# Seven half-size products instead of eight in the first matrix product of an MLP over 512 tokens

## The chip, the cores and the metric

The program runs on one core of one Trainium2 chip, in float32 throughout. The metric is the time of one execution on the device in microseconds, median of the runs shown. The engines are TensorE (matrix products and transposes; PE, and PEld for its weight loads), VectorE (DVE), ScalarE (ACT), GpSimd (POOL, which here only issues DMAs) and SyncE (SP, which issues the stream of weight loads). Each takes its own instructions in order, and they wait for each other on semaphores. TensorE writes to eight PSUM banks of 128 partitions x 512 float32.

## The reference, cut to what matters

Two blocks of two layers each on 256 latent tokens of width 1024. The change is in layer 0 of the first block, which also carries 256 context tokens. Its MLP, called MLP0 here, is

```python
def squared_relu_mlp(h, w1, w2):
    return jnp.square(jax.nn.relu(h @ w1)) @ w2
...
        x = x + mod_l[:, 5] * squared_relu_mlp(h_l, mlp_w1[l], mlp_w2[l])
        if need_ctx:
            ...
            xc = xc + mod_c[5] * squared_relu_mlp(h_c, mlp_w1[l], mlp_w2[l])
```

with w1 of 1024 x 4096 and w2 of 4096 x 1024. Layer 1 of the same block mixes tokens with S5, a state-space scan. Its tables depend on parameters alone, so the kernel builds them during MLP0: step sizes and discretised parameters, powers, "levels", and then for each of eight blocks of groups the matrices called ends, from-state and lags.

## The kernel before, in words

Each engine has one long method list, and the order of the work on it is written out by hand. Weights come through a ring of six slots of 1 MB (128 x 2048 float32); SP loads them in a fixed list (`sync_stream`, issue at L312) and waits for `weights_used`, which TensorE counts up with the first matmul of a tile (`mm`, L222, where all products are recorded). `tile_begins` (L213) waits for a slot and arms that count; `tile_opens` (L3144) waits without arming it.

**Banks.** VectorE and ScalarE each count what they have drained (`vector_released`, `scalar_released`). When TensorE hands a bank to an engine it notes the count at which the bank is free again (`hand`, `freed`, L110 to L118), and waits for that count before it writes there again. As the counts run in the order of the handing, a bank is free only when all that was handed over before it is drained too.

**MLP0** (`tensor_mlp0` L845, `vector_mlp0` L901) goes in two halves of 2048 hidden columns. Its hidden values lie in `big` as `h1T`, 16 f tiles of 128 x 512 (256 latents, then 256 context tokens), and its input in `h_columns` (`hT`, 8 chunks of the 1024 channels x 512 tokens). In the first product, each f tile takes eight matmuls of 512 columns into one of six banks in turn (`mlp0_bank`), and VectorE takes the relu from PSUM and then the square (L906, L908). A tile of w1 serves two f tiles. In the second product each half of the output columns (s = 0, 1) takes four tiles of w2 (parts 0 to 3); in each part the four blocks of 128 tokens (t = 0 to 3) get four matmuls of 512 columns, in one bank for each t. In half 0 VectorE adds the result to the rows (L939, L941), in half 1 it also norms them and TensorE turns them (`vector_rows_normed` L771, `tensor_turn_normed` L720). The waits for four hidden tiles at the start of each part of s = 0 are on `hidden_tiles`.

**What is placed beside it.** In half 0 the first product carries on TensorE two gates (L625, transposes into banks 6 and 7), `tensor_s5_turn_a` after f = 4, which waits for 36 S5 loads that POOL issues from the start of MLP0 on (L1813), and four `tensor_s5_turn_c`. VectorE's share is `vector_norm_scales` after f = 0, `vector_s5_turned_a` and `_c`, `vector_s5_parameters` (L1884 to L1973, with ScalarE's exponentials and sines L2026 in between) after f = 9, `vector_s5_powers` (L1976 to L2003) after f = 12 and `vector_s5_levels` (L2006) after f = 14. The second product of half 0 carries the S5 blocks 0 to 3, the first product of half 1 blocks 4 to 7: VectorE builds ends (`vector_s5_ends`, L2050 to L2058 of `s5_product` and the copy L2065) and from-state (the same, and the copy L2073); TensorE turns the ends (`tensor_s5_ends`, L2084, four steps into banks 6 and 7) and multiplies the lags (`tensor_s5_lags`, L2088); ScalarE copies both out (`scalar_s5_build`, L2115); POOL stores them with 34 DMAs a block (`pool_s5_store`, L2137). In half 1 ends of block 4 + f // 4 are built by VectorE after f = 0, 4, 8, 12 and turned by TensorE after the f tiles 2 and 3 behind; from-state is built after f = 2, 6, 10, 14, and its lags stand after the next f tile 4, 8, 12 and, for block 7, after the first t of the second product.

**The form that the change takes** is in use elsewhere: the feed-forward of the second block (`tensor_ffn` L2717, `vector_ffn` L2838) multiplies a unit of two tiles by seven products with sums of weights (L2822, 1024 elements) and sums of PSUM quarters (L2856, 256 columns), and turns four blocks of its hidden rows (L2734) in each unit.

The constants and semaphores that the change moves: `lag`, `lengths`, `raw`, `rope_mla`, `rope_ret`, `gains`, `lgr`, `dec`, `dlen` have buffers of their own, all used before MLP0, and `scalar_gamma` and `vector_gamma` (L1242, L1257) wait on five semaphores.

## Time and profile before

| | |
|---|---|
| median of three runs | 2465.72 us (2463.5 to 2465.96) |
| the profiled execution's own time | 2466.3 us |
| its span from first to last instruction | 2464.3 us |
| mean granted TensorE clock | 0.974 of full |
| TensorE, VectorE, ScalarE, GpSimd busy | 94%, 54%, 17%, 8% of the span |
| MLP0, first product of half 0 | 417.5 to 535.5 us |
| second product of half 0 | 535.5 to 660.9 us |
| first product of half 1 | 660.9 to 782.7 us |

The span is what the rows are counted in; what lies around it is 2 us. A stage belongs to whichever engine is busy all through it. The idle time in square brackets on a row is that of the engine just before it, with what ended it. Two records in the profile stand for one float32 matmul of the code, so an f tile has 16. A record's own duration overlaps the next one's, so a rate is read from start to start. A row of a stretch gives its length, then busy time and records of PE, PEld, DVE, ACT and POOL, then the granted clock, the DMA share and GB/s.

### The profile page before, as it was taken

The page shows a single profiled execution, that of the slowest core. Times are in us where ns is not written, and L with a number is a line of the kernel's source. Part 1 is how long each engine was busy: PE and PEld are TensorE (multiplying, and loading weights), DVE is VectorE, ACT ScalarE, POOL GpSimd, SP SyncE. Part 2 cuts the span into 40 slices and gives each one's busy share as a digit, 9 for nine tenths or more (in the row PEclk, how much of TensorE's full clock was granted, in tenths as well). Part 3 has the DMA queues.
Part 4 walks back from the last instruction along what each step waited for, and adds up shares of the span by engine and source line. Part 5 has one row for each costly group of instructions (what it writes and reads, how often), then busy time and mean ns, then how long its engine had stood idle before and what let it go on. Part 6 is the DMA issues. An engine that isn't in the chain of part 4 may idle for free.

```text
span 2464.3 us, 27851 instructions
## 1 busy us (share of the span) xinstructions
PE 2321.7 (94%) x10818; PEld 1515.9 (62%) x10818; DVE 1324.3 (54%) x2569; ACT 423.3 (17%) x933; POOL 205.5 (8%) x396
## 2 busy tenths in 40 slices
PE   7999889999999976899999999889999999988998
PEld 3445554444444443468678866658867876656885
DVE  2136743286464039134548763358767775147775
ACT  2122532001011025210001101321101110132110
POOL 1000001205546020000001000000000000000000
PEclk9999999999999986999999999999999999999999
DMA  7546303324444239534556554325455554614543
GB/s 279 203 151 236 137 18 83 90 69 154 154 150 156 88 100 378 168 123 141 160 194 193 154 169 128 128 86 185 152 165 173 166 159 146 187 35 154 169 139 102
DMA packets 253506, 371.05 MB, mean 151 GB/s; under 512 B 24838, under 2 KB 182016, under 8 KB 248640
## 3 DMA queue, kind: packets, MB, share of 16 engines
q1 hardware_dynamic: 235856, 332.30, 41.6%
q0 software_dynamic: 16752, 36.44, 4.6%
q8 instruction: 87, 1.43, 0.2%
q10 hardware_dynamic: 768, 0.53, 0.1%
q14 instruction: 43, 0.35, 0.0%
HBM read 345.10 MB, written 22.02 MB: 149 GB/s over the span
## 4 chain that ended last, share of the span: by engine, by line
PE 82%; DVE 11%; issue 2%; ACT 2%; DMA 1%; POOL 1%; SPq 0%; DVEq 0%; ACTq 0%; POOLq 0%
PE banks L222 73%; DMA weights<-in_ada_w 1%; PE banks L2734 1%; PE banks L3346 1%; PE banks L1381 1%; PE banks L447 1%; DVE big L2822 1%; PE banks L2084 1%; POOL big L1828 1%; PE banks L3332 0%; PE banks L2497 0%; PE banks L1059 0%; PE banks L1415 0%; DVE normed_rows L1682 0%; DVE big L2809 0%
## 5 line engine op out<-in xcount | busy, mean ns | idle before, releaser
L222 PE MATMUL banks<-weights,big 128*128 128x256 f32 (+4 forms) x2128 | 576.9, 442 | 11.3 <-DVE big L1073 9.4
L222 PE MATMUL banks<-weights,h_columns 128*128 128x256 f32 (+4 forms) x1664 | 537.5, 478 | 13.7 <-issue 5.5
L222 PEld LDWEIGHTS banks<-weights,big 128*128 128x128 f32 (+2 forms) x2128 | 339.9, 185 | 207.6 <-issue 139.1
L222 PEld LDWEIGHTS banks<-weights,h_columns 128*128 128x128 f32 x1664 | 317.0, 193 | 212.5 <-issue 154.2
L222 PE MATMUL banks<-h_columns,weights 128*128 128x512 f32 (+1 forms) x1024 | 338.9, 491 | 4.2 <-ACTq L2522 2.4
L222 PEld LDWEIGHTS banks<-h_columns,weights 128*128 128x128 f32 x1024 | 195.6, 193 | 133.7 <-issue 115.0
L222 PE MATMUL banks<-big 128*128 128x256 f32 x1040 | 235.6, 383 | 15.2 <-DVE big L2809 8.2
L222 PEld LDWEIGHTS banks<-big 128*128 128x128 f32 x1040 | 199.5, 192 | 44.8 <-issue 8.9
L2856 DVE TENSOR_TENSOR big<-banks,big 128x256 f32<-128x256 f32 x308 | 130.2, 423 | 91.5 <-PE banks L222 85.9
L2150 POOL DMA_DIRECT2D s_inside<-kernel_lags x256 | 127.4, 506 | 42.9 <-ACT statistics L2134 40.6
L222 PE MATMUL banks<-normed_rows,big 128*128 128x384 f32 (+2 forms) x384 | 119.7, 447 | 2.8 <-issue 1.9
L2644 DVE TENSOR_TENSOR normed_rows<-weights 128x384 f32<-128x384 f32 x120 | 67.0, 558 | 100.9 <-PE banks L222 98.5
L2897 POOL DMA_DIRECT2D row_vectors<-in_ln_g x6 | 3.3, 544 | 1313.5 <-DVE statistics L2944 947.5
L2822 DVE TENSOR_TENSOR big<-weights 128x1024 f32<-128x1024 f32 x87 | 106.6, 1225 | 3.0
L2822 DVE TENSOR_TENSOR big<-weights,big 128x1024 f32<-128x1024 f32 x86 | 105.3, 1225 | 2.9
L222 PEld LDWEIGHTS banks<-normed_rows,big 128*128 128x128 f32 (+1 forms) x384 | 62.5, 177 | 44.4 <-issue 3.4
L222 PE MATMUL banks<-big,h_columns 128*128 128x256 f32 x352 | 83.3, 379 | 0.0
L222 PE MATMUL banks<-weights,silu_c 128*32 128x512 f32 x384 | 58.6, 721 | 24.5 <-DMA weights<-in_ada_w 21.6
L760 DVE TENSOR_TENSOR normed_rows<-banks,row_vectors 128x512 f32<-128x512 f32 x16 | 11.1, 692 | 125.4 <-PE banks L222 125.2
L906 DVE TENSOR_SCALAR normed_rows<-banks 128x512 f32<-128x512 f32 x32 | 22.1, 692 | 101.2 <-PE banks L222 100.7
L2644 DVE TENSOR_TENSOR normed_rows<-weights,normed_rows 128x384 f32<-128x384 f32 x120 | 67.0, 558 | 4.2
L1073 DVE COPY big<-banks 128x512 f32<-128x512 f32 (+5 forms) x50 | 31.4, 629 | 70.1 <-PE banks L222 59.2
(482 smaller groups left out, 2255.1 us busy)
## 6 DMA issues: line engine op xcount, KB each, us to landing
weights<-in_mlp_w SPq DMA_DIRECT2D x52, 1024.0 KB, 5.4
weights<-in_ada_w SPq DMA_DIRECT2D x48, 1024.0 KB, 8.6
weights<-in_ffn_w_gate SPq DMA_DIRECT2D x44, 1024.0 KB, 5.4
weights<-in_ffn_w_up SPq DMA_DIRECT2D x44, 1024.0 KB, 5.5
weights<-in_ffn_w_down SPq DMA_DIRECT2D x48, 768.0 KB, 4.3
weights<-in_w_out SPq DMA_DIRECT2D x12, 1024.0 KB, 6.1
weights<-in_mlp_w SPq DMA_DIRECT2D x16, 768.0 KB, 4.4
weights<-in_w_in SPq DMA_DIRECT2D x16, 768.0 KB, 4.4
```

The costliest lines, as they stand in the source:

```text
L222: ins = T.engine.matmul(out, lhsT, rhs, start=start, stop=stop)
L447: ins = T.engine.matmul(self.ps[:, bank, 2 * j:2 * j + 2], self.ada_rows[:, n % 2 if buffer is None else buffer, j * P:(j + 1) * P], self. ...
L1073: return (lane.engine.copy if lane.name == "scalar" else lane.engine.tensor_copy)(out, in_)
L1381: ins = e.matmul(self.ps[:, n % 2, c0:TOK], self.qkT[0:QK, h % 2, 0, t * P:(t + 1) * P], self.qkT[0:QK, h % 2, 1, c0:TOK], start=True, sto ...
L1828: e.dma_start(self.b_bar[half, c, q::4, :], src).then_inc(s, 16)
L2084: ins = T.engine.transpose(self.ps[:, b, j * P:(j + 1) * P], self.ends_t[:, c, g, :], self.ident[:, :])
L2150: e.dma_start(dst, src).then_inc(self.sem("inside_stored"), 16)
L2644: V.engine.tensor_tensor(out, in0, in1, ALU.subtract).then_inc(self.sem("down_sums"), 1)
L2734: ins = T.engine.transpose(self.ps[:, 7, o:o + P], self.hidden_rows[:, t, f * P:(f + 1) * P], self.ident[:, :])
L2822: V.engine.tensor_tensor(out, in0, in1, ALU.subtract).then_inc(self.sem("weight_sums"), 1)
L2856: e.tensor_tensor(out, self.ps[:, b, 0:256], other, ALU.add).then_inc(self.sem(name), 1)
L3346: ins = e.matmul(out, self.zT[:, h0 + j, t * P:(t + 1) * P], self.zT[:, 12 + g:16:2, 0:keys], start=True, stop=True)
```

## The change

The first product of MLP0 is computed by seven products of quarters (a Strassen-Winograd form) instead of eight. The quarters are those of the input channels (0 to 3, 4 to 7), of the tokens (latents, context) and of two f tiles, which form a pair; there are eight pairs in a half. A product is four matmuls of 256 columns into half a bank. Pair p uses three banks, a, b, c = 0, 1, 2 or 3, 4, 5. VectorE makes four sums of tokens once and four sums of weights a pair, and adds the products up by seven sums of a PSUM half bank; it makes the weight sums of pair p + 2 after the sums of p. ScalarE copies the first product out, and relu and square go to ScalarE. The fourth product of a pair stands in TensorE's text after bank a of the next pair, and takes bank a a second time.

The work beside it is placed by pair: VectorE's parameters after pair 4, powers after pair 6, levels after pair 7, all of them ahead of the lower-left sum of their pair. In half 1 VectorE builds ends of blocks 4 to 6 after pairs 0, 3, 5 and from-state after 1, 4, 7; TensorE turns the ends in pairs 1, 4, 6, after b and after c, and multiplies the lags after pairs 2 and 5, those of block 6 after the first t of the second product. Block 7 is built behind the pairs and turned in the second product of half 1, parts 0 and 1. Constants are put in one buffer that token and weight sums reuse, gamma's five semaphores become two, and `scalar_s5_build` is cut in two methods, for ends and for lags, with the same instructions.

The core of the diff:

```diff
+    PAIRS = 8
+    ENDS_AT, LAGS_AT = (1, 4, 6), (2, 5)
+    ENDS_BUILT_AT, FROM_BUILT_AT = (0, 3, 5), (1, 4, 7)
     @staticmethod
-    def mlp0_bank(half, n):
-        return (24 * half + n) % 6
+    def mlp0_bank(s, t):
+        return ((2, 0, 1, 3), (4, 5, 2, 3))[s][t]
...
+    def tensor_mlp0_pairs(self, T, half):
+        first_pair = lambda p: (half, p) == (0, 0)
+        def product(bank, place, lhs, rhs, user):
+            out = self.ps[:, bank, place * N_LAT:(place + 1) * N_LAT]
+            for k in range(4):
+                ins = self.mm(T, out, lhs[:, k, :], rhs[:, k, :], k == 0, k == 3)
+            if user:
+                ins.then_inc(self.sem("psum_for_" + user), 1)
+        def free(bank):
+            T.engine.wait_ge(*T.freed(bank))
+        def tokens(p, j):
+            if first_pair(p):
+                T.engine.wait_ge(self.sem("token_sums"), T.due("token_sums"))
+            return self.mlp0_token_sum(j)
+        def weights(p, j, w):
+            T.engine.wait_ge(self.sem("down_sums"), T.due("down_sums"))
+            return self.mlp0_weight_sum(p, j, w)
+        def fourth(p, w):
+            a = 3 * (p % 2)
+            free(a)
+            product(a, 0, w[:, 4:8, P:2 * P], tokens(p, 3), "vector")
+            T.hand([a], "vector")
+        h, last = self.hT, None
+        for p in range(self.PAIRS):
+            a, b, c = (3 * (p % 2) + j for j in range(3))
+            slot = self.tile_opens(T) if p else self.tile_begins(T)
+            w = self.ring[:, slot, :].rearrange("p (k n) -> p k n", n=256)
+            free(a)
+            product(a, 0, w[:, 0:4, 0:P], h[:, 0:4, 0:N_LAT], None)
+            product(a, 1, w[:, 4:8, 0:P], h[:, 4:8, 0:N_LAT], "scalar")
+            T.hand([a], "vector")
+            if p:
+                fourth(p - 1, last)
+                T.first = True
+            free(b)
+            product(b, 0, weights(p, 0, w), tokens(p, 0), None)
+            product(b, 1, weights(p, 1, w), tokens(p, 1), "vector")
+            T.hand([b], "vector")
+            self.tensor_mlp0_beside(T, half, p, 0)
+            free(c)
+            product(c, 0, weights(p, 2, w), h[:, 4:8, N_LAT:TOK], None)
+            product(c, 1, weights(p, 3, w), tokens(p, 2), "vector")
+            T.hand([c], "vector")
+            self.tensor_mlp0_beside(T, half, p, 1)
+            last = w
+        fourth(p, last)
+    def tensor_mlp0_beside(self, T, half, p, late):
+        if half == 0:
+            if late and p < 2:
+                self.tensor_gate(T, 0, [(5, p)], [6, 7])
+            if late and p == 2:
+                self.tensor_s5_turn_a(T)
+            if late and p in (3, 4):
+                for n in (2 * p - 6, 2 * p - 5):
+                    self.tensor_s5_turn_c(T, n)
+            return
+        if p in self.ENDS_AT:
+            gb = 4 + self.ENDS_AT.index(p)
+            self.tensor_s5_ends(T, gb, 2 * late)
+            self.tensor_s5_ends(T, gb, 2 * late + 1)
+        if late and p in self.LAGS_AT:
+            self.tensor_s5_lags(T, 4 + self.LAGS_AT.index(p))
...
+    def vector_mlp0_weight_sum(self, V, half, p, j):
+        tile = self.mlp0_tiles[half] + p
+        if j == 0:
+            V.engine.wait_ge(self.sem(f"slot{tile % SLOTS}_loaded"), 16 * (tile // SLOTS + 1))
+        w = self.ring[:, tile % SLOTS, :].rearrange("p (k n) -> p k n", n=256)
+        first, second = w[:, 0:4, 0:P], w[:, 0:4, P:2 * P]
+        third, fourth = w[:, 4:8, 0:P], w[:, 4:8, P:2 * P]
+        sums = [self.mlp0_weight_sum(p, i, w) for i in range(4)]
+        in0, in1 = ((second, fourth), (sums[0], first), (third, sums[1]), (first, second))[j]
+        V.engine.tensor_tensor(sums[j], in0, in1, ALU.subtract if j else ALU.add).then_inc(self.sem("down_sums"), 1)
+        V.engine.wait_ge(self.sem("down_sums"), V.due("down_sums"))
+    def vector_mlp0_pairs(self, V, half):
+        def add(out, bank, place, other, name="vector_step"):
+            V.engine.tensor_tensor(out, self.ps[:, bank, place * N_LAT:(place + 1) * N_LAT], other, ALU.add)                .then_inc(self.sem(name), 1)
+            V.engine.wait_ge(self.sem(name), V.due(name))
+        def quarters(p):
+            return [self.h1T[:, f, o:o + N_LAT] for f in (2 * p, 2 * p + 1) for o in (0, N_LAT)]
+        def lower_left(p):
+            left = quarters(p)[2]
+            V.engine.wait_ge(self.sem("psum_for_vector"), V.due("psum_for_vector"))
+            add(left, 3 * (p % 2), 0, left, "vector_released")
+            V.engine.sem_inc(self.sem("hidden_summed"), 1)
+        def weight_sums(p):
+            for j in range(4):
+                self.vector_mlp0_weight_sum(V, half, p, j)
+        def taken():
+            V.engine.wait_ge(self.sem("psum_for_vector"), V.due("psum_for_vector"))
+        for p in range(self.PAIRS):
+            a, b, c = (3 * (p % 2) + j for j in range(3))
+            upper_left, upper_right, left, right = quarters(p)
+            V.engine.wait_ge(self.sem("quarter_copied"), V.due("quarter_copied"))
+            add(upper_left, a, 1, right, "vector_released")
+            if p:
+                lower_left(p - 1)
+            taken()
+            add(upper_right, b, 1, right)
+            taken()
+            add(left, c, 1, upper_right)
+            add(upper_right, b, 0, upper_right)
+            add(right, b, 0, left, "vector_released")
+            add(upper_right, c, 0, upper_right, "vector_released")
+            V.engine.sem_inc(self.sem("hidden_summed"), 1)
+            if p + 2 < self.PAIRS - 1:
+                weight_sums(p + 2)
+            if p == self.PAIRS - 2:
+                weight_sums(p + 1)
+            self.vector_mlp0_beside(V, half, p)
+        lower_left(p)
+    def vector_mlp0_beside(self, V, half, p):
+        if half == 0:
+            if p == 0:
+                self.vector_norm_scales(V, 1, 0)
+            if p == 2:
+                self.vector_s5_turned_a(V)
+            if p in (3, 4):
+                for n in (2 * p - 6, 2 * p - 5):
+                    self.vector_s5_turned_c(V, n)
+            if p == 4:
+                self.vector_s5_parameters(V)
+            if p == 6:
+                self.vector_s5_powers(V)
+            if p == 7:
+                self.vector_s5_levels(V)
+            return
+        if p in self.ENDS_BUILT_AT:
+            self.vector_s5_ends(V, 4 + self.ENDS_BUILT_AT.index(p))
+        if p in self.FROM_BUILT_AT:
+            self.vector_s5_from_state(V, 4 + self.FROM_BUILT_AT.index(p))
+    def scalar_mlp0_pairs(self, A, half):
+        def squared(f):
+            row = self.h1T[:, f, :]
+            A.engine.wait_ge(self.sem("hidden_summed"), A.due("hidden_summed"))
+            A.engine.activation(row, row, ACT.Relu).then_inc(self.sem("scalar_step"), 1)
+            A.engine.wait_ge(self.sem("scalar_step"), A.due("scalar_step"))
+            A.engine.activation(row, row, ACT.Square).then_inc(self.sem("hidden_tiles"), 1)
+            A.engine.wait_ge(self.sem("hidden_tiles"), A.due("hidden_tiles"))
+        for p in range(self.PAIRS):
+            A.engine.wait_ge(self.sem("psum_for_scalar"), A.due("psum_for_scalar"))
+            A.engine.copy(self.h1T[:, 2 * p + 1, N_LAT:TOK], self.ps[:, 3 * (p % 2), 0:N_LAT]).then_inc(self.sem("quarter_copied"), 1)
+            A.engine.wait_ge(self.sem("quarter_copied"), A.due("quarter_copied"))
+            if p:
+                squared(2 * p - 2)
+                squared(2 * p - 1)
+            if half == 0 and p < 2:
+                self.scalar_gate_rows(A, (p,), [6, 7, 6, 7])
+                if p:
+                    self.scalar_gates_done(A)
+            if half == 0 and p == 4:
+                self.scalar_s5_parameters(A)
+            if half and p in self.ENDS_AT:
+                self.scalar_s5_build_ends(A, 4 + self.ENDS_AT.index(p))
+            if half and p in self.LAGS_AT:
+                self.scalar_s5_build_lags(A, 4 + self.LAGS_AT.index(p))
+        squared(2 * p)
+        squared(2 * p + 1)
+    def scalar_mlp0(self, A):
+        self.scalar_mlp0_pairs(A, 0)
+        for gb in range(4):
+            self.scalar_s5_build_ends(A, gb)
+            self.scalar_s5_build_lags(A, gb)
+        self.scalar_mlp0_pairs(A, 1)
+        self.scalar_s5_build_lags(A, 6)
+        self.scalar_s5_build_ends(A, 7)
+        self.scalar_s5_build_lags(A, 7)
-            for f in range(16):
-                if f % 2 == 0:
-                    slot = self.tile_begins(T)
-                    w = self.ring[:, slot, :].rearrange("p (k n) -> p k n", n=256)
-                b = self.mlp0_bank(half, f)
-                T.engine.wait_ge(*T.freed(b))
-                for k in range(KT):
-                    ins = self.mm(T, self.ps[:, b, :], w[:, k, (f % 2) * P:(f % 2 + 1) * P], self.hT[:, k, :],
-                                  k == 0, k == KT - 1)
-                ins.then_inc(self.sem("psum_for_vector"), 1)
-                T.hand([b], "vector")
-                if half == 0 and f in (1, 2):
-                    self.tensor_gate(T, 0, [(5, f - 1)], [6, 7])
-                if half == 0 and f == 4:
-                    self.tensor_s5_turn_a(T)
-                if half == 0 and 5 <= f < 9:
-                    self.tensor_s5_turn_c(T, f - 5)
-                if half and f % 4 == 0 and f:
-                    self.tensor_s5_lags(T, 4 + f // 4 - 1)
-                if half and f % 4 == 2:
-                    self.tensor_s5_ends(T, 4 + f // 4, 0)
-                    self.tensor_s5_ends(T, 4 + f // 4, 1)
-                if half and f % 4 == 3:
-                    self.tensor_s5_ends(T, 4 + f // 4, 2)
-                    self.tensor_s5_ends(T, 4 + f // 4, 3)
+            self.tensor_mlp0_pairs(T, half)
             for s in range(2):
                 for part in range(4):
                     slot = self.tile_begins(T)
...
-                        b = self.mlp0_bank(half, 16 + TT * s + t)
+                        b = self.mlp0_bank(s, t)
                         if part == 0:
                             T.engine.wait_ge(*T.freed(b))
                         for k in range(4 * part, 4 * part + 4):
@@ -887,12 +1089,14 @@
                             ins.then_inc(self.sem("psum_for_vector"), 1)
                             T.hand([b], "vector")
                         block, gb = 4 * (part % 2) + t, 2 * s + part // 2
-                        if half == 0 and 3 <= block < 7:
+                        if half and s == 0 and part == 0 and t == 0:
+                            self.tensor_s5_lags(T, 6)
+                        if half:
+                            gb = 7 if s == 0 and part < 2 else None
+                        if gb is not None and 3 <= block < 7:
                             self.tensor_s5_ends(T, gb, block - 3)
-                        if half == 0 and block == 7:
+                        if gb is not None and block == 7:
                             self.tensor_s5_lags(T, gb)
-                        if half and s == 0 and part == 0 and t == 0:
-                            self.tensor_s5_lags(T, 7)
                         if half and s and part == 3 and t >= 2:
                             self.tensor_turn_normed(T, t - 2, self.TURN_MLP0[t - 2])
...
+            for p in range(2):
+                for j in range(4):
+                    if (half, p) == (0, 0):
+                        if j == 0:
+                            V.engine.wait_ge(self.sem("hT_from_scalar"), 3)
+                        if j < 3:
+                            self.vector_mlp0_token_sum(V, j)
+                    self.vector_mlp0_weight_sum(V, half, p, j)
+                if (half, p) == (0, 0):
+                    self.vector_mlp0_token_sum(V, 3)
+            self.vector_mlp0_pairs(V, half)
             if half:
-                self.vector_rows_normed(V, 1, 0, lambda s, t: self.mlp0_bank(1, 16 + TT * s + t), self.TURN_MLP0)
+                self.vector_s5_ends(V, 7)
+                self.vector_s5_from_state(V, 7)
+                self.vector_rows_normed(V, 1, 0, self.mlp0_bank, self.TURN_MLP0)
                 continue
...
```

## Rows read from the trace of the kernel before

**Rows 1.** The page's busy times, and the chain that ended last, by engine.
```profile
PE 2321.7 (94%) x10818; PEld 1515.9 (62%) x10818; DVE 1324.3 (54%) x2569; ACT 423.3 (17%) x933; POOL 205.5 (8%) x396
...
PE 82%; DVE 11%; issue 2%; ACT 2%; DMA 1%; POOL 1%; SPq 0%; DVEq 0%; ACTq 0%; POOLq 0%
```

**Rows 2.** Busy time of each engine in three stages of MLP0.
```profile
417.50:535.50 118.00, 116.74 (x292) 53.13 (x293) 50.65 (x126) 6.12 (x11) 24.91 (x36) 0.98 0.32 91
535.50:660.90 125.40, 123.67 (x769) 59.37 (x767) 77.00 (x100) 12.56 (x29) 52.22 (x104) 1.00 0.42 139
660.90:782.70 121.80, 121.80 (x665) 58.67 (x656) 78.75 (x86) 12.02 (x29) 67.04 (x134) 1.00 0.45 147
```

**Rows 3.** Timeline (start, length, engine, line), TensorE in half 0's first product.
```profile
417.50 16.66 PE L222 MATMUL banks<-h_columns,weights 128*128 128x512 f32 x32 [2.44 <-ACTq L2522]
...
442.62 13.90 PE L222 MATMUL banks<-h_columns,weights 128*128 128x512 f32 x32
...
457.77 0.33 PE L1845 MATMUL banks<-identity,aux 64*128 64x64 f32 x2 [1.26 <-DMA aux<-in_ln_b]
...
465.51 7.03 PE L222 MATMUL banks<-h_columns,weights 128*128 128x512 f32 x16
...
472.38 0.60 PE L1855 MATMUL banks<-identity,big 128*128 128x128 f32 x4
```

**Rows 4.** Timeline, TensorE in the second block's feed-forward by seven products.
```profile
1339.38 5.34 PE L222 MATMUL banks<-big 128*128 128x256 f32 x24
1344.56 0.60 PE L2734 MATMUL banks<-identity,big 128*128 128x128 f32 x4
```

**Rows 5.** Groups of half 0's first product, VectorE's square; L906 has the same mean.
```profile
L908 DVE TENSOR_TENSOR big<-normed_rows 128x512 f32<-128x512 f32 x14 | 9.7, 693 | 0.5
```

**Rows 6.** Timeline, VectorE's sums from PSUM in the feed-forward, two in a row.
```profile
1332.30 0.88 DVE L2856 TENSOR_TENSOR big<-banks,big 128x256 f32<-128x256 f32 x2
```

**Rows 7.** Timeline, ScalarE: a table load, and a copy of 512 columns.
```profile
496.25 1.28 ACT L2029 ACT_TABLE_LOAD   x1 [51.96 <-DVE statistics L1889]
...
551.87 0.58 ACT L2122 COPY aux<-banks 128x512 f32<-128x512 f32 x1 [49.64 <-PE banks L2084]
```

**Rows 8.** Timeline, VectorE's first and last of parameters, powers, levels; TensorE's wait behind.
```profile
496.02 0.15 DVE L1889 COPY statistics<-identity 128x1 f32<-128x1 f32 x1
...
514.96 0.69 DVE L1973 COPY big<-big 128x1024 f32<-128x1024 f32 x1
...
520.04 0.23 DVE L1981 TENSOR_TENSOR s_parameters<-s_powers 128x64 f32<-128x64 f32 x1
...
534.14 0.42 DVE L2003 COPY normed_rows<-s_powers 64x512 f32<-64x512 f32 x1
...
541.92 0.20 DVE L2023 TENSOR_SCALAR powers_of_two<-powers_of_two 128x64 f32<-128x64 f32 x1
...
551.12 0.66 PE L2084 MATMUL banks<-identity,big 128*128 128x128 f32 x4 [1.73 <-DVE statistics L2065]
```

**Rows 9.** Timeline, VectorE in half 1: first and last of seven for ends.
```profile
669.61 1.22 DVE L2050 TENSOR_TENSOR big<-normed_rows,big 128x1024 f32<-128x1024 f32 x1
...
676.92 0.15 DVE L2065 COPY statistics<-identity 128x1 f32<-128x1 f32 x1
```

**Rows 10.** Timeline, SP's queue: the first five loads of the stored ends.
```profile
826.89 55.19 SPq L312 DMA_DIRECT2D weights<-s_ends  x5
```

**Rows 11.** Two stretches at a low granted clock, and TensorE's row before the second.
```profile
416.10:422.90 6.80, 5.40 (x7) 2.33 (x8) 0.98 (x4) 1.26 (x4) 5.37 (x8) 0.50 0.39 108
1068.00:1074.90 6.90, 5.15 (x15) 3.98 (x14) 1.37 (x4) 1.50 (x4) 0.00 (x0) 0.51 0.26 71
...
1067.45 1.45 PE L726 MATMUL banks<-identity,normed_rows 128*128 128x128 f32 x8 [3.50 <-DVE normed_rows L716]
```

**Rows 12.** Timeline, TensorE in a feed-forward unit after two idle times.
```profile
2247.37 5.42 PE L222 MATMUL banks<-big 128*128 128x256 f32 x24 [3.30 <-DVE big L2809]
...
2262.64 7.13 PE L222 MATMUL banks<-big 128*128 128x256 f32 x24 [2.36 <-DVE big L2822]
```

More of the change, by code:

```diff
@@ L834, in list_mlp0 @@
         a = self.a
+        self.mlp0_tiles = []
         for half in range(2):
+            self.mlp0_tiles.append(sum(isinstance(entry, tuple) for entry in self.slots))
             self.load_rows_of_columns(a["mlp_w1"][0, :, half * 2048:(half + 1) * 2048], 2048)
@@ new lines, in mlp0_weight_sum @@
+    def mlp0_weight_sum(self, p, j, w):
+        if j == 3:
+            return w[:, 0:4, P:2 * P]
+        if p % 2 and p < self.PAIRS - 1:
+            place = self.h1T[:, 13 + j, :]
+        else:
+            place = (self.early[:, 1024:1536], self.early[:, 1536:2048], self.ada_rows[:, 1, :])[j]
+        return place.rearrange("p (k n) -> p k n", k=4)
+    def tensor_mlp0_pairs(self, T, half):
[44 more added lines that the diff above has]
+        fourth(p, last)
@@ new lines, in vector_mlp0_token_sum @@
+    def vector_mlp0_token_sum(self, V, j):
+        first, second = self.hT[:, 0:4, 0:N_LAT], self.hT[:, 0:4, N_LAT:TOK]
+        third, fourth = self.hT[:, 4:8, 0:N_LAT], self.hT[:, 4:8, N_LAT:TOK]
+        sums = [self.mlp0_token_sum(i) for i in range(4)]
+        in0, in1 = ((second, first), (fourth, sums[0]), (fourth, second), (third, sums[1]))[j]
+        V.engine.tensor_tensor(sums[j], in0, in1, ALU.subtract).then_inc(self.sem("token_sums"), 1)
+        V.engine.wait_ge(self.sem("token_sums"), V.due("token_sums"))
@@ L2126, in scalar_s5_build, with scalar_s5_build_lags @@
         A.engine.wait_ge(self.sem("ends_turned"), A.due("ends_turned"))
+    def scalar_s5_build_lags(self, A, gb):
+        e = A.engine
         if gb:
@@ L3725, in _ @@
             K.scalar_rows_normed(A, 0, 1, K.TURN_MIXER1)
-            K.scalar_gate(A, 2, [6, 7, 6, 7])
-            K.scalar_s5_parameters(A)
-            for gb in range(G // GB):
-                K.scalar_s5_build(A, gb)
+            K.scalar_mlp0(A)
             K.scalar_table(A, ACT.Sqrt)
```

84 lines of the change are left out of this document (34 added, 50 removed).

## The prediction

> **What bounds the kernel now.** I read the busy shares first: TensorE is busy 94% of the span, VectorE 54%, ScalarE 17%, and the chain that ended last lies 82% on TensorE [rows 1]. Then the stretches of MLP0: first product of half 0, second product, first product of half 1. TensorE is busy 116.7 of 118.0 us, 123.7 of 125.4 and all of 121.8 [rows 2]. So here work taken from TensorE is worth its whole time, as long as no wait takes its place. VectorE is busy 51 and 79 us of the two first products, but in lumps, and the lumps decide below.
>
> **The gain.** A matmul of the code is two records (each f tile has 16). Sixteen records of 512 columns go from 465.51 to 472.38, 0.429 us each [rows 3]; a first product has 256: 109.9 us. In the second block's feed-forward, which already multiplies by seven products, 24 records of 256 columns go from 1339.38 to 1344.56, 0.216 each [rows 4]. A pair needs 28 matmuls, 56 records, 12.1 us; eight pairs 96.6. Each half saves 13.3, both 26.6. The weight loads keep up at 256 columns there, so I charge nothing for them.
>
> **VectorE's new load.** Before, an f tile costs it two passes of 512 columns, 0.69 us each [rows 5]. After, a pair has 7 sums from PSUM of 256 columns at 0.45 with the gap (two in 0.88) [rows 6] = 3.1, and 4 weight sums of 512 elements. The nearest row is the 512-element SBUF multiply, 0.69, 0.72 with the gap [rows 5]: 2.9. Sum 6.0 of 12.1 us: it keeps up on average. The token sums (1024 elements, 1.22 each as in [rows 9]) and the first weight sums start at 417.5. TensorE begins at the low clock there, 32 records in 16.66 us where 13.90 is usual, 2.8 lost [rows 3]; it asks for sums only after its first eight matmuls, so they are hidden, and the 2.8 stays. ScalarE gets a copy of 256 columns and four passes of 512 a pair, at 0.58 [rows 7] at most 2.9 of 12.1: hidden, even with a table load of 1.28 at each pass. The merged gamma semaphores and the constants in one buffer add no instruction and lie before MLP0: nothing. SP and POOL issue the same DMAs.
>
> **What VectorE's lumps cost now.** TensorE's order in pair p is bank a (3.45), the fourth product of p-1 (1.73), b (3.45), c (3.45). Bank a of pair p+2 needs VectorE's lower-left sum of p, which it does only after all that stands beside p. From the end of c(p) TensorE can so do a, fourth, b and c once, 12.1 us, and then waits. Before, six banks of 6.9 us each covered 41 us, which is why the long stretches below cost nothing [rows 2]. After c(p) VectorE needs 0.3 to see it, 1.8 for four sums, 2.9 for weight sums, then its S5 work, then 0.9 for two sums.
>
> Stall A, parameters. They run from 496.02 (the copy that asks for dt) to 515.65, 19.65 us with two ScalarE table loads in them [rows 8]. I walked the queues from 417.5: pair 2 ends at 456.5 and waits for the S5 loads until 457.8, as now [rows 3]; c(4) ends at 483.2, VectorE starts the parameters at 489.6 (0.3 + 1.8 + 2.9 + 1.45 for two turned blocks) and gives bank 0 back at 510.2. TensorE has done a, fourth, b, c of pair 5 by 496.2. Wait: 14.0.
>
> Stall B, powers: from 520.04 to 534.60 [rows 8], 14.6. c(6) ends at 522.3, VectorE is back at 542.3 with the sum that frees bank 3 for the fourth product of 6; TensorE has done a, fourth, b, c of pair 7 by 534.4. Wait: 7.9. The levels (534.6 to 542.1 less two f tiles of 1.45 between them: 4.6 [rows 8]) come after c(7), and the lower-left sum they delay is needed only by the fourth bank of the second product, 10 us on: hidden. VectorE then has the first S5 ends at 557.4, before TensorE asks at 557.8; before, TensorE waited 1.73 there [rows 8]: a gain of 1.7.
>
> Half 0 comes to -13.3 + 14.0 + 7.9 - 1.7 = +6.9.
>
> Half 1: S5 ends and from-state take 7.5 each [rows 9], and TensorE's transposes of the ends stand after b of the very next pair. From the end of c(0): VectorE 0.3 + 1.8 + 2.9 + 7.4 = 12.4, TensorE 8.6 until it asks: wait 3.8. The same at pair 4: 3.8. Pair 6 has no weight sums before it, its ends are ready as asked: 0.1. The lags of block 6 are asked 5.2 after c(7), and VectorE gives them 9.6 after: wait 4.4. The lags at pairs 2 and 5 are covered by under 1 us. Block 7's ends and lags move into the second product with the same durations, 3.3 us that leave the first; their stores then end some 30 us later, but SP's loads of the ends stand behind a slot until 826.89 even now [rows 10], about when those stores land, and the five loads are issued one by one over 55 us: hidden. Half 1: -13.3 + 3.8 + 3.8 + 0.1 + 4.4 = -1.2. Together +5.7.
>
> **The clock.** Waits can cost a second time. [...] After an idle time of 2.36, 24 records take 7.13 instead of 5.42: 1.7 lost; after 3.30 once nothing [rows 12]. [...] I take 1.7 for the three short ones (nearest the 2.36 row in kind) and 2.8 for A and B, the loss at 417.5: 5.1 + 5.6 = 10.7. [...]
>
> **Sum.** +5.7 + 10.7 = +16.4 against the profiled execution's 2466.3 (span 2464.3), which stands 0.6 above the median of the three runs; against 2465.7 this gives **2482**.
>
> **Rivals.**
> 1. *No clock loss at the short stalls, or nowhere.* They are within 1.1 us of the 3.30 that cost nothing. Without the 5.1: 2477; without all 10.7: 2471.4. For it: VectorE may release a bank earlier than I count; against it: A and B are far longer than anything that stayed warm. 0.15 for the first, 0.07 for the second, which is still slower.
> 2. *The other side: faster.* One mechanism: the long blocks don't hold TensorE, because VectorE gets to them earlier than I have it. The place is a(6), and the fourth product of 6; the price is A, B and their clock, 14.0 + 7.9 + 5.6 = 27.5, so about 2455; it decides when parameters start over 14 us sooner against c(5). For it: VectorE's total in half 0 (25 + 23 + 5 + 43 of S5) is below 97 of 118. Against: it is in order, and parameters follow c(4)'s sums in the text. 0.12, with what lies between.
> 3. *VectorE slower than counted.* If strided weight sums take 1.0 instead of 0.72 (a 1024-element one takes 1.22 [rows 9], the upper bound 1.25 each with the gap), four of them stand before each of four stalls: +1.1 each, and up to +2.2: 2487 to 2491, and with every clock loss at 3.4 near 2495. 0.16.
>
> **How the numbers follow.** The forecast as it stands, 2478 to 2488, has 0.50. About 0.2% (5 us) is what a measurement of this kernel tells from no change. Faster by more takes rival 2, 0.12; within 0.2% the rest of rival 2 and the end of rival 1, 0.08; slower 0.80. Leaving out some 0.1 on each side, the range goes from 2463 to 2492.
>
> **What would show it.** In the after's waits of TensorE: one near 14 us at about 496 for a bank that VectorE frees after L1973's copy, one near 8 at about 534 after L2003's, three of about 4 us in half 1, on the copies of the ends (L2065) and from-state (L2073). 448 records of 256 columns a half at 0.216 us. The clock row should read below 1.00 just behind each. VectorE near 90 of some 126 us in half 0's first product; ScalarE below 30%. The second product of half 0 should start near 547 instead of 535.5. It is wrong if the two long waits are missing or short, or if weight sums or the 256-column records cost more than their nearest rows.

## The result, and the profile after

The changed kernel takes **2483.7 us** (median of 4 runs, 2481.36 to 2487.51) where the kernel before takes 2465.01 on the same chip (4 runs, 2463.5 to 2465.96): a ratio of 1.0078, interval [1.006, 1.0095], 18.7 us slower. The profiled execution took 2484.41 (span 2482.6), 0.7 above its median; against the 2464.3 of the span before it is 18.3 longer, and the parts below are worked out against that.

The page's busy times and the chain that ended last, against [rows 1]:

```profile
PE 2302.5 (93%) x11202; PEld 1592.3 (64%) x11202; DVE 1376.7 (55%) x2685; ACT 470.0 (19%) x1013; POOL 206.4 (8%) x396
...
PE 81%; DVE 13%; issue 2%; ACT 2%; DMA 1%; POOL 1%; DVEq 0%; SPq 0%; ACTq 0%; POOLq 0%
```

TensorE has 384 more records and is still busy 19 us less; the chain has moved from TensorE's 82% to 81%, and VectorE's share from 11 to 13%. So the saving is real, and something took back more than it: idle time in which TensorE waits for VectorE. The waits of TensorE on VectorE between 417 and 812 us (engine, tile and line that waits, what it waits for; us in total, times, longest):

```profile
PE banks L224 <- DVE big L967: 22.0, 2, 14.1
PE banks L2278 <- DVE statistics L2259: 7.7, 2, 3.8
PE banks L2293 <- DVE statistics L2267: 4.5, 1, 4.5
```

L967 is the sum that empties a bank, L2259 the copy that ends a block of S5 ends and L2267 the one that ends from-state (L2065 and L2073 in the kernel before). The kernel before has none of these waits; there TensorE waited 1.73 for the first ends and 1.26 for the S5 loads [rows 3, 8]. The wait for the S5 loads is 3.16 now; it is taken up below. Where they lie is told by TensorE's timeline, half 0's first product and half 1:

```profile
486.40 3.62 PE L224 MATMUL banks<-h_columns,weights 128*128 128x256 f32 x16
489.85 1.89 PE L224 MATMUL banks<-early_constants,weights 128*128 128x256 f32 x8
491.58 3.62 PE L224 MATMUL banks<-normed_rows,big 128*128 128x256 f32 x16
495.03 1.89 PE L224 MATMUL banks<-h_columns,big 128*128 128x256 f32 x8
496.76 1.89 PE L224 MATMUL banks<-h_columns,weights 128*128 128x256 f32 x8
512.78 5.50 PE L224 MATMUL banks<-h_columns,weights 128*128 128x256 f32 x16 [14.13 <-DVE big L967]
...
546.91 3.78 PE L224 MATMUL banks<-early_constants,weights 128*128 128x256 f32 x8 [7.91 <-DVE big L967]
...
697.12 1.78 PE L2278 MATMUL banks<-identity,big 128*128 128x128 f32 x8 [3.84 <-DVE statistics L2259]
...
742.54 1.97 PE L2278 MATMUL banks<-identity,big 128*128 128x128 f32 x8 [3.85 <-DVE statistics L2259]
...
800.58 0.36 PE L2293 MATMUL banks<-aux,big 64*16 64x112 f32 x1 [4.48 <-DVE statistics L2267]
```

The first five lines are bank a of pair 5, the fourth product of pair 4, bank b, and the two products of bank c: once round, 12.1 us, and then TensorE stands. What VectorE did meanwhile (its timeline, first and last instructions of the parameters, and the sums behind them):

```profile
485.79 1.80 DVE L967 TENSOR_TENSOR big<-banks,big 128x256 f32<-128x256 f32 x4 [3.10 <-PE banks L224]
487.74 0.69 DVE L961 TENSOR_TENSOR early_constants<-weights 128x512 f32<-128x512 f32 x1
...
490.64 1.42 DVE L2072 TENSOR_SCALAR big<-banks 128x512 f32<-128x512 f32 x2
492.09 0.15 DVE L2083 COPY statistics<-identity 128x1 f32<-128x1 f32 x1
...
511.03 0.69 DVE L2167 COPY big<-big 128x1024 f32<-128x1024 f32 x1
511.75 3.29 DVE L967 TENSOR_TENSOR big<-banks,big 128x256 f32<-128x256 f32 x7
...
545.98 0.42 DVE L2197 COPY normed_rows<-s_powers 64x512 f32<-64x512 f32 x1
```

Four sums of pair 4, four weight sums of 0.69, two turned blocks, and then the parameters from 492.09 to 511.72 with no sum in them. The second sum after them ends at about 512.65, and TensorE goes on at 512.78. The powers end at 546.40 in the same way, and TensorE goes on at 546.91 after one sum.

The stages, as in [rows 2], and then stretches behind waits (stretch, length, busy times, and after them PEclk, the granted clock):

```profile
416.80:550.50 133.70, 108.50 (x484) 93.61 (x485) 82.63 (x193) 27.38 (x48) 24.95 (x36) 0.90 0.30 80
550.50:674.00 123.50, 123.50 (x769) 59.50 (x767) 73.55 (x93) 14.47 (x33) 52.45 (x104) 1.00 0.43 141
512.80:516.50 3.70, 3.70 (x9) 2.98 (x10) 2.10 (x5) 1.25 (x2) 0.00 (x0) 0.51 0.00 0
546.90:550.60 3.70, 3.69 (x9) 2.97 (x10) 3.20 (x11) 1.96 (x4) 0.00 (x0) 0.50 0.00 0
697.10:700.50 3.40, 3.38 (x13) 3.03 (x14) 1.27 (x3) 2.27 (x4) 0.00 (x0) 0.54 0.00 0
742.50:748.60 6.10, 6.06 (x19) 5.17 (x20) 1.27 (x3) 2.43 (x4) 0.00 (x0) 0.50 0.01 3
800.50:806.60 6.10, 6.02 (x117) 3.56 (x118) 5.85 (x7) 2.08 (x5) 3.06 (x6) 0.50 0.48 183
```

TensorE is busy 108.5 us of 133.7 in half 0's first product where it was busy 116.7 of 118.0: 8 us less busy (part of the saving is lost again at the low clock), 24 us more idle. VectorE is busy 83 of 133.7, 62%, and still it is what TensorE waits for. The second product, which the change leaves alone but for the banks, takes 123.5 where it took 125.4, since the wait of 1.73 before the first ends is gone. Behind each wait the granted clock is 0.50 to 0.54 for 3.4 to 6.1 us of work.

From its first matmul to the wait before the S5 stage MLP0 takes 504.2 us (416.75 to 920.98), 20.9 more than before (417.50 to 900.81, 483.3). Half 0 with both its products is 13.9 of them (half 1 begins at 674.01, before at 660.93), half 1 the other 7.0. TensorE came to MLP0 0.75 earlier, and what follows MLP0 took 1.9 less: 18.3. The 0.75 says nothing of the merged constants and semaphores: over the profiles below MLP0 begins anywhere from 414.65 to 417.42, and no run tests those edits alone.

### The profile page after: what moved, and what is told of

Read it like the earlier page. It is cut to its first block, busy times and chain, and to the rows that moved or that the text cites. A ratio compares the mean times of both kernels' runs of the same rounds, so it can differ in the third digit from the quotient of the medians.

```text
span 2482.6 us, 28949 instructions
## 1 busy us (share of the span) xinstructions
PE 2302.5 (93%) x11202; PEld 1592.3 (64%) x11202; DVE 1376.7 (55%) x2685; ACT 470.0 (19%) x1013; POOL 206.4 (8%) x396
## 4 chain that ended last, share of the span: by engine, by line
PE 81%; DVE 13%; issue 2%; ACT 2%; DMA 1%; POOL 1%; DVEq 0%; SPq 0%; ACTq 0%; POOLq 0%
PE banks L224 72%; DMA weights<-in_w_in 1%; PE banks L2931 1%; PE banks L1575 1%; PE banks L3543 1%; PE banks L2278 1%; PE banks L449 1%; DVE big L3019 1%; DVE big L967 1%; POOL big L2022 1%; PE banks L3529 0%; DVE normed_rows L1876 0%; PE banks L2694 0%; PE banks L1253 0%; DVE big L3006 0%
## 5 line engine op out<-in xcount | busy, mean ns | idle before, releaser
L224 PE MATMUL banks<-h_columns,weights 128*128 128x256 f32 x896 | 206.6, 390 | 18.2 <-DVE big L967 14.1
L224 PEld LDWEIGHTS banks<-h_columns,weights 128*128 128x128 f32 x896 | 174.9, 197 | 44.1 <-issue 14.5
L3053 DVE TENSOR_TENSOR big<-banks,big 128x256 f32<-128x256 f32 x308 | 130.2, 423 | 91.4 <-PE banks L224 85.8
L224 PE MATMUL banks<-normed_rows,big 128*128 128x384 f32 (+2 forms) x480 | 141.3, 433 | 1.8 <-issue 0.9
L224 PEld LDWEIGHTS banks<-normed_rows,big 128*128 128x128 f32 (+1 forms) x480 | 80.8, 179 | 45.7 <-issue 2.2
L967 DVE TENSOR_TENSOR big<-banks,big 128x256 f32<-128x256 f32 x112 | 47.6, 425 | 75.9 <-PE banks L224 65.2
```

Source lines behind the costliest of these rows:

```text
L224: ins = T.engine.matmul(out, lhsT, rhs, start=start, stop=stop)
L967: V.engine.tensor_tensor(out, self.ps[:, bank, place * N_LAT:(place + 1) * N_LAT], other, ALU.add) .then_inc(self.sem(name), 1)
L3053: e.tensor_tensor(out, self.ps[:, b, 0:256], other, ALU.add).then_inc(self.sem(name), 1)
```

## The experiments

**Theory.** VectorE is quick enough but in order. Its long blocks (parameters, powers, ends, from-state) hold back the sum that empties a bank, and the changed code gives TensorE one pair, 12.1 us, of work to cover them, where six banks gave 41. Each wait then costs a second time by the clock (0.50 to 0.54 granted behind the five above). **Rivals:** that the seven-product form itself is slow (256-column records, weight loads, strided sums); that VectorE's total is the bound; that the clock is lowered for something other than idle time; that the squares on ScalarE cost something. Seven kernels ran, on two chips; each is compared with the kernel before on its own chip (2465.08 us, 30 runs, for the first four; 2464.6, 11 runs, for the last three), and the ratios are of runs side by side. The changed kernel itself has two ratios, 1.0078 (above) and 1.0065 (below, its interval 1.0047 to 1.0082); the differences that follow use the second, and with the first every gain over the changed kernel would be 3 us larger. The times expected of the first four kernels were reckoned down from 2483.7, so the falls are the better test of them.

**The clock alone.** The same kernel with useless matmuls where TensorE would stand:

```
+    def tensor_fill(self, T, n):
+        T.engine.wait_ge(*T.freed(6))
+        for k in range(n):
+            T.engine.matmul(self.ps[:, 6, 0:N_LAT], self.ident[:, :], self.hT[:, k % 4, 0:N_LAT], start=True, stop=True)
...
+            if (half, p) == (0, 6):
+                self.tensor_fill(T, 31)
```

and in the same way 17 before the last fourth product of half 0, 6 before the S5 loads are used, 8 before the ends of pairs 1 and 4, 10 before the lags of block 6.

> The changed kernel with useless products put on TensorE in front of each of its long waits in MLP0, a little shorter than the wait (6, 31, 17, 8, 8 and 10 matmuls of 256 columns at 0.43 us, against waits of 3.2, 14.1, 7.9, 3.8, 3.8 and 4.5 us). The output is the same. Theory (VectorE's long blocks make the waits, and the falls of the clock behind them are a cost of their own, read from the changed kernel's trace as 1.5 + 1.9 + 1.9 + 1.7 + 3.4 + 3.4 = 13.8 us): the waits shrink to under 1 us each, the work behind them starts when it did, the granted clock stays 1.00 from 423 us to the end of MLP0, and the time falls by 10 to 14 us, to 2470 to 2474. Rival (the slow stretches behind the waits are no cost, as VectorE sets the pace there too): no change, 2481 to 2486.

Measured: 2467.04 us (2463.74 to 2469.87, 10 runs), 1.0015 [1.0006, 1.0024]. TensorE's timeline and waits, and windows that hold the two first products:

```profile
494.80 13.54 PE L874 MATMUL banks<-h_columns,identity 128*128 128x256 f32 x62
...
PE banks L224 <- DVE big L980: 1.2, 2, 0.7
PE banks L2292 <- DVE statistics L2273: 0.8, 2, 0.4
...
416.70:550.00 133.30, 132.06 (x603) 112.28 (x603) 85.20 (x212) 28.46 (x50) 22.87 (x33) 0.99 0.32 88
...
675.00:800.00 125.00, 123.92 (x879) 102.02 (x878) 93.93 (x130) 32.82 (x63) 52.51 (x106) 1.00 0.40 132
```

The filling took the place of the waits (13.54 of the 14.13), so no useful work could start sooner by it, and yet MLP0 took 492.0 us, 12.2 less than in the changed kernel's first profile and 9.6 less than in its second (below), where the S5 loads came in time to cost nothing by the clock. TensorE is kept busy, the clock stays at 0.99 to 1.00, and most of the second price of the waits (some 13 us in the first profile, by its windows) is gone. By the ratios the kernel gained 0.50% against the changed one (below), 12.3 us, within the 10 to 14 expected; the time lies under the range given. The waits cost twice, and this experiment gives back the second price alone.

**One half alone.** Half 0's first product as before (16 f tiles of 512 columns, with squares on VectorE), half 1's by seven products, its token sums made at half 1's start:

```
-            self.tensor_mlp0_pairs(T, half)
+            if half:
+                self.tensor_mlp0_pairs(T, half)
+            for f in range(0 if half else 16):
...
+                b = f % 6
```

> Half 0 computes its first product as the kernel before (eight products, relu and square on VectorE, banks 0 to 5 in turn), half 1 as the changed one; the four token sums are made at the start of half 1. Theory: half 0 costs what it did before, and half 1 gains 13.3 and loses 3.8 + 3.8 + 4.5 in waits and 0 to 10 in the clock, so the time is 2464 to 2474 (2472 with the clock losses of the changed kernel's trace), 10 to 14 us under the changed kernel. Rival (the form itself costs more than its rows, in each half alike): half of the loss stays, 2474 to 2476, and the trace shows it in the rate of the 256-column records.

Measured: 2467.14 us (2463.33 to 2470.99, 10 runs), 1.0007 [0.9993, 1.0021]. From TensorE's timeline:

```profile
683.62 1.94 PE L2318 MATMUL banks<-identity,big 128*128 128x128 f32 x8 [5.03 <-DVE statistics L2299]
...
787.00 0.36 PE L2333 MATMUL banks<-aux,big 64*16 64x112 f32 x1 [4.48 <-DVE statistics L2307]
```

The waits of 14.1 and 7.9 are gone with half 0's pairs. Those of half 1 are as in the changed kernel (the one at pair 4, not shown, is 3.85), but the first is 1.2 longer, since the token sums stand ahead of the ends on VectorE. Half 0 takes 243.4 us as before, though its second product waits 1.23 for a bank, as it uses the changed kernel's banks, and then only 0.26 for the first ends. In half 1 the gain of 13.3 is given back by 13.4 of waits, and what they cost by the clock (0.51 granted in 683.6 to 687.0 and in 787.0 to 793.0) comes on top: MLP0 takes 8.1 us more than before in this profile, all of it in half 1. It is the profile of the longest of the ten runs. The medians show only 2 us, within what can be told from no change. So half 1 alone gains nothing, and what the whole change loses beyond it lies in half 0.

**One block shorter.** The last seven instructions of the parameters (the scaling of b, 8.2 us on VectorE) are left out, so b isn't scaled:

```
-        e.tensor_tensor(t[0], b[:, 0], w[0], ALU.mult).then_inc(self.sem("vector_step"), 1)
...
-        e.tensor_copy(b[:, 0], l).then_inc(self.sem("vector_step"), 1)
-        V.engine.wait_ge(self.sem("vector_step"), V.due("vector_step"))
```

> The changed kernel without the last seven instructions of VectorE's parameters block (the six products and sums and the copy of 1024 elements that scale b by the step size), 8.2 us of the 19.65: that part of the computation is left out. Theory (TensorE waits for bank a of pair 6 until VectorE is through the block, and for nothing else): the 14.1 us wait shrinks one to one, to 5.9, the others stay, and the time falls by 8.2, to 2475 (2473 to 2478). Rival (some other engine or a transfer holds the bank, or the wait moves on to the next): the time falls by less than 4 us.

Measured: 2470.29 us (median of 10: nine from 2465.94 to 2477.2, one of 2553.31), 1.0027 [1.0013, 1.0042]. TensorE's timeline:

```profile
499.94 6.62 PE L224 MATMUL banks<-h_columns,weights 128*128 128x256 f32 x16 [5.85 <-DVE big L967]
...
535.19 3.78 PE L224 MATMUL banks<-early_constants,weights 128*128 128x256 f32 x8 [7.91 <-DVE big L967]
```

The wait behind the parameters fell from 14.13 to 5.85, 8.3 us for 8.2 us of VectorE's work, and the one behind the powers stayed to the hundredth. That is the theory in one number: TensorE's wait is the block's length less a fixed cover. The time fell by 9.4 us going by the ratios, whose intervals leave room for some 5 us either way, so it can't be told from the 8.2 expected; it lies under the 2473 to 2478 given. In this profile the wait for the S5 loads was also 0.9, where the changed kernel's two profiles have 3.2 and 1.7; that part belongs to no theory here.

**Cut in pieces, half 0.** Parameters and powers as generators, cut into twelve pieces that are worked off between the sums of pairs 3 to 7; ScalarE's part of the parameters comes at pair 3, ahead of its squares; the levels move behind the first from-state of the second product. Every instruction of the changed kernel is still there, and with the same operands:

```
+        for _ in range({(3, 0): 1, (3, 1): 1, (4, 1): 1, (5, 1): 3, (6, 1): 3, (7, 1): 3}.get((p, late), 0)):
+            next(self.pieces)
```

> The changed kernel with VectorE's parameters and powers of half 0 cut in twelve pieces of 1.6 to 6.6 us, which stand between the sums of pairs 3 to 7 so that no lower-left sum comes late; ScalarE's part is at pair 3; the levels stand after from-state of block 0. The same instructions. Theory: the waits of 14.1 and 7.9 go, with their 3.8 us of clock, and at most 2 us come back at the first transposes of ends: 2483.7 less 24 to 26, so 2456 to 2461, faster than before. Rival (VectorE's total work in half 0 is what holds TensorE, not its order): the waits spread over the pairs, and the time falls by less than 12 us, to over 2471.

Measured: 2454.17 us (2451.34 to 2458.39, 9 runs), 0.9961 [0.9951, 0.9971]: faster than the kernel before, and a little under the range I had given. MLP0 takes 474.4 us. TensorE's waits there, and the one at the first ends:

```profile
PE banks L2297 <- DVE statistics L2268: 9.1, 3, 3.8
PE banks L2312 <- DVE statistics L2277: 4.5, 1, 4.5
...
536.54 0.66 PE L2297 MATMUL banks<-identity,big 128*128 128x128 f32 x4 [1.44 <-DVE statistics L2268]
```

No wait on a sum is left (there is no line with L967), and half 1, which is untouched, has its 3.84, 3.84 and 4.48 as in the changed kernel. The order of the work alone was worth about 1.04%, 26 us: 22.0 us of waits and the clock that went with them, less the 1.44 at the first ends. A bound by VectorE's total, or slow sums, could not have given that, since VectorE does the same work over half 0.

**The changed kernel again**, beside the next two on the same chip.

> The changed kernel as it is, on the chip of the other runs, so that they can be compared with it. Its profile gave one wait for the S5 loads (3.2 us) that the four kernels run so far had at 0.9 to 1.5. Theory: that wait and the clock's falls differ from run to run and the five waits on VectorE don't: 14.1, 7.9, 3.8, 3.8 and 4.5 again within 0.1, the wait for the loads 0.9 to 3.2, and a time of 2479 to 2484. Rival (the waits on VectorE depend on the run too): one of them is off by over 0.5.

Measured: 2481.23 us (2477.43 to 2482.39, 6 runs), 1.0065 [1.0047, 1.0082]. The waits of TensorE in MLP0:

```profile
PE banks L224 <- DVE big L967: 22.1, 2, 14.1
PE banks L2278 <- DVE statistics L2259: 7.7, 2, 3.8
PE banks L2293 <- DVE statistics L2267: 4.5, 1, 4.5
...
PE banks L2039 <- DMA aux<-in_ln_b: 1.7, 1, 1.7
```

Every wait on VectorE repeats within 0.1 us. What doesn't repeat is the wait for the S5 loads, 1.7 here and 3.2 in the first profile.

**Cut in pieces, both halves.** In addition half 1's ends and from-state in halves of 3.7 us, one at a time between sums, with TensorE's part moved to suit:

```
-    ENDS_AT, LAGS_AT = (1, 4, 6), (2, 5)
+    ENDS_AT, LAGS_AT = (2, 4, 6), (3, 5)
...
+            plan = {(0, 1): 1, (1, 0): 1, (1, 1): 1, (2, 0): 1, (3, 0): 1, (3, 1): 1, (4, 0): 1, (4, 1): 1,
+                    (5, 0): 1, (5, 1): 1, (6, 0): 1, (7, 0): 1}
```

> As pieces0, and in half 1 the ends and from-state of blocks 4 to 6 in halves of 3.7 us, one after the lower-left sum and one behind the weight sums; TensorE turns ends in pairs 2, 4, 6 and multiplies lags after pairs 3, 5 and in the second product. Theory: the waits of 3.8, 3.8 and 4.5 go with the 5 to 8 us of the clock behind them, and VectorE, with 2 x 3.7 + 6.05 us of work in a pair of 12.1 plus 1.1 of turns, is just fast enough: 15 to 19 us under pieces0's 2454, 2435 to 2440, or 25 to 30 under the kernel before. Rival (VectorE's load in half 1 is too much in any order): waits of 1 to 4 us stay at several pairs, 2442 to 2450.

Measured: **2435.52 us** (2431.2 to 2443.21, 6 runs), 0.9885 [0.9864, 0.9907]: 29 us below the kernel before, 46 below the changed one. It computes all that the reference asks. TensorE's waits in MLP0, VectorE's timeline where the parameters now pass into the powers, and the two first products:

```profile
PE banks L2045 <- DMA aux<-in_ln_b: 2.8, 1, 2.8
...
PE banks L2301 <- DVE statistics L2272: 1.5, 1, 1.5
...
497.03 1.45 DVE L967 TENSOR_TENSOR big<-banks,big 128x256 f32<-128x256 f32 x3
...
505.33 0.69 DVE L2176 COPY big<-big 128x1024 f32<-128x1024 f32 x1
...
509.18 1.45 DVE L967 TENSOR_TENSOR big<-banks,big 128x256 f32<-128x256 f32 x3
...
417.40:525.20 107.80, 104.94 (x483) 91.56 (x484) 75.66 (x169) 26.75 (x47) 24.91 (x36) 0.96 0.37 100
650.40:756.60 106.20, 105.81 (x726) 92.44 (x722) 89.22 (x130) 30.66 (x60) 51.12 (x102) 1.00 0.49 164
```

VectorE comes back to its sums at 497.03 and at 509.18, one round of TensorE apart. It is busy 76 of the 108 us of half 0's first product (the levels now stand behind it), and 89 of 106 in half 1's, 84%, with TensorE busy all but 0.4 us. MLP0 takes some 22 us less than in the kernel before, of the 26.6 that the arithmetic saves. The waits for the S5 loads and the first ends are 1.3 longer than before, 0.4 is new, and the clock behind the 2.83 takes another 1.7 (16 records in 5.17 where 3.45 is usual); the rest of the difference I have not traced.

**The squares back on VectorE.** Relu and square of each f tile on VectorE, ScalarE with the copies alone:

```
+        def squared(f):
+            row = self.h1T[:, f, :]
+            V.engine.tensor_scalar(row, row, 0.0, None, ALU.max).then_inc(self.sem("vector_step"), 1)
...
+            V.engine.tensor_tensor(row, row, row, ALU.mult).then_inc(self.sem("hidden_tiles"), 1)
```

> The changed kernel with relu and square on VectorE again, at the places in its order where ScalarE's are released, two passes of 512 columns (1.45 us with the gaps) after the sums of c and two after the lower-left sum. Theory (every VectorE instruction between c(p) and the awaited sum is on the path at each of the waits): each of the five waits grows by 1.45 us, as the passes after the lower-left sum come behind the release: 7 us more, 2487 to 2491. VectorE's mean load (8.9 of 12.1 us a pair) costs nothing beside that. Rival (moving the squares is worth nothing, as VectorE keeps up on average): the time stays within 2 us of the changed kernel's.

Measured: 2491.93 us (2487.63 to 2493.68, 4 runs), 1.0107 [1.0087, 1.0127], 10.7 above the changed kernel. TensorE's waits in MLP0, and VectorE's two groups:

```profile
PE banks L224 <- DVE big L967: 24.2, 2, 15.2
PE banks L2272 <- DVE statistics L2253: 12.8, 4, 5.0
PE banks L2287 <- DVE statistics L2261: 6.7, 3, 5.5
...
L977 DVE TENSOR_TENSOR big<-big 128x512 f32<-128x512 f32 x31 | 21.5, 692 | 1.1
L975 DVE TENSOR_SCALAR big<-big 128x512 f32<-128x512 f32 x31 | 13.6, 437 | 1.1
```

Each wait is longer by 1.1 us, which is one tile's relu and square (0.437 + 0.692), and at pair 6, where my walk through the queues had a wait of 0.1, there is one of 2.7; two of 0.6 come at the lags. I had expected 1.45 each and 2487 to 2491, with the relu at the 0.69 of [rows 5]; that row reads from PSUM, this one from SBUF. The move to ScalarE is thus a good part of the change, worth about 0.4%: it shortens the waits, though VectorE would keep up on average without it.

## Why the prediction was right

The forecast was 2482, the result 2483.7. Its steps, one by one:

- **The gain.** In the timeline of pair 5 above, 16 records take 3.45 us from start to start and 8 take 1.73, 0.216 each, as taken from the feed-forward [rows 4]. The weight loads don't hold them up. MLP0 with nearly all waits removed is 22 us shorter than before, so at least that much of the 26.6 is there.
- **VectorE's load.** Sums of 0.425 us and weight sums of 0.69: rival 3, strided sums of 1.0, fell. I said "near 90 of 126" for VectorE in half 0; it was 83 of 134, and ScalarE's 27 of 134 is below the 30%. VectorE keeps up on average, as the text had it.
- **The waits of half 0.** Predicted 14.0 and 7.9, measured 14.13 and 7.91. The text calls the second one's place the fourth product of pair 6; by its own walk ("a, fourth, b, c of pair 7 by 534.4") and by the row at 546.91 it is the fourth product of pair 7, and bank 3. The slip was in the name alone. The 1.73 before the first ends is gone. The second product starts at 550.49, where 547 was forecast, later by about what the S5 loads took (below).
- **The waits of half 1.** Predicted 3.8, 3.8, 0.1 and 4.4; measured 3.84, 3.85, none and 4.48.
- **The clock.** Predicted 10.7 for the five waits. Read off the windows, each as the time at the low clock (0.50 to 0.54 granted, near the 0.50 and 0.51 of [rows 11]) less what it would have taken at full: 1.9 and 1.8 behind the long ones, 1.6, 3.1 and 3.1 behind the short ones, 11.5. So the sum was near, but its parts were the wrong way round: the long waits don't cost more than the short ones. The clock fell behind all five here, against my rival 1 (in another kernel of this study one such wait cost nothing, below). No run shows the 3.4 a wait that takes rival 3 near 2495; behind the five the windows showed 1.6 to 3.1. And `filled`, which leaves the groups' spacing alone and removes the idle time, brings the clock back, to 0.99 and 1.00 over the two first products.
- **The term that was mis-sized** is the one charged at nothing new: "waits for the S5 loads until 457.8, as now". The wait was 3.16 instead of 1.26, and with the clock behind it it cost another 1.6 (459.08 to 463.93 for 16 records, 4.85, where 3.45 is usual, and 0.2 in the turn before them):

```profile
458.47 0.47 PE L2039 MATMUL banks<-identity,aux 64*128 64x64 f32 x2 [3.16 <-DMA aux<-in_ln_b]
...
458.40:461.90 3.50, 3.43 (x10) 2.78 (x11) 2.84 (x7) 0.00 (x0) 0.00 (x0) 0.51 0.00 0
```

  The loads landed 0.7 later than before, and TensorE came 1.2 earlier, because MLP0 began 0.75 earlier and lost less by the low clock at its start. Over the profiles of this study that wait is 0.9 to 3.7 us, 1.7 when the changed kernel ran again; what makes the loads land when they do was not tried.
- **The start** of MLP0 lost about 2.1 by the low clock instead of 2.8.

Together: half 0, 6.9 and 0.1 for the two waits, 1.9 for the loads, 3.7 and 1.6 for the clock, less 0.7 at the start, is 13.5 of the 13.9 measured; half 1, -1.2 and 0.1 for the waits, 7.8 for the clock, is 6.7 of 7.0. That is 20.2 of 20.9, and 2.6 come off outside MLP0. Against the 16.4 of the forecast the loads are what is new, 3.5 us, and the stages that the change doesn't touch hide most of that. So that 2482 and 2483.7 lie so near is in part luck: the waits and the sum of their clock were right, and an error of 3.5 in MLP0 met one of 2.6 the other way outside it. From the first matmul of the S5 stage to the end the profiles took between 1547.7 and 1553.1 us, and `filled`'s 1545.3, so differences below some 8 us between two profiles say nothing of an edit unless they are seen in MLP0 itself.

Rival 2 (faster, since VectorE reaches the long blocks earlier) fell: they begin where the order of the text puts them, 492.09 instead of the 489.6 of my walk. It named the right lever all the same: when the same work is put between the sums the kernel is at 2454, and with half 1 at 2436.

## What to carry to other kernels

An engine that is busy 62% of a stage can still be the bound of it: what counts is the longest block that stands ahead of a release, against the work that its consumer has in hand. When a new form makes a buffer come back twice in a round, work out that cover anew (here 41 us became 12), and cut every block of the producing engine to less than it. Then count each wait of TensorE twice, once for itself and once for the clock behind it, which took from nothing to 3.1 us more here.

## What the runs showed of the hardware

- The same wait can cost differently. After waits of 3.84 and 3.85 in one profile the clock stayed low for 3.4 and for over 6 us, and in the run with half 0 in pieces it did not fall at all after 3.84. A wait of 14.13 cost 1.9 by the clock and one of 3.16 cost 1.6. The window behind the wait that cost nothing:

```profile
669.40:673.00 3.60, 3.57 (x21) 3.26 (x22) 1.27 (x3) 2.43 (x4) 0.00 (x0) 1.00 0.00 0
```

- 80 useless matmuls put where TensorE would have stood idle made the kernel some 12 us faster, with no useful work begun sooner by them.
- A maximum with a constant over 512 fp32 columns takes VectorE 437 ns from SBUF (`vector_squares`), and 692 from PSUM (the kernel before). A sum or product of two SBUF operands takes 692 in either form of the tile, strided or not.
- ScalarE's relu and square after its sine and exponential ran without a table load: the two of 1.28 us, at 492.32 and 496.47, stand ahead of the exponential and the sine, and none follows to 550.5. Over half 0's first product each pass takes 0.63 us, and the copy of 256 columns 0.37.
